# Two projections of the first block in three fp32r passes on rounded parts and rests

## What was changed

The input projection's last six slabs and the output projection's four go from the fp32 way to the three passes. `lat_hi`/`lat_lo` are the rounded part and the rest of the normalized input, `mix_hi`/`mix_lo` those of the mixed attention output. Rounded slabs get two places each (`in_at`, `out_at`), so slab n can be rounded only when slab n-2 has been used.

The places of the parts:

```diff
+        lat_hi, lat_lo = view(R, AT["big2"], KT, SEQ), view(R, AT["big2"] + SLAB, KT, SEQ)
+        mix_hi, mix_lo = view(R, AT["mid_a"], KT, SEQ), view(R, AT["big2"], KT, SEQ)
+        in_at, out_at = slabs_at("mid_a"), [AT["mid_v"] + SLAB, AT["big1"] + 3 * SLAB]
```

PE's list:

```diff
+            in_parts = dict(rest=lambda k: lat_lo[:, k, :], hi_at=in_at)
+            pe.wait_ge(*c.need(lo_ready, KT))
-            to_features(4, lat, SEQ, act_freed, begin=False, end=False)
+            to_features(4, lambda k: lat_hi[:, k, :], SEQ, act_freed, begin=False, end=False, **in_parts)
...
-            to_tokens(1, 256, LT, act_freed)
+            to_tokens(1, 256, LT, act_freed, parts=(lat_hi, lat_lo), hi_at=in_at)
             pe.wait_ge(*c.need(rot_done, 3))
...
-            to_tokens(1, 256, LT, act_freed)
+            to_tokens(1, 256, LT, act_freed, parts=(lat_hi, lat_lo), hi_at=in_at)
...
-            to_features(4, lambda k: mix1[:, k, :], SEQ, dve_freed, after=one_behind(hT, SEQ),
-                        first_rows=lambda: pe.wait_ge(*c.need(turned_freed)))
+            def later_mix(k):
+                if k >= KT - 4:
+                    pe.wait_ge(*c.need(turned_freed))
+            to_features(4, lambda k: mix_hi[:, k, :], SEQ, dve_freed, after=one_behind(hT, SEQ), rest=lambda k: mix_lo[:, k, :],
+                        hi_at=out_at, last_rows=later_mix)
```

ACT's list:

```diff
+            for k in range(KT):
+                act.wait_ge(*c.need(scaled))
+                act.activation(lat_hi[:, k, :], hT[:, k, 0:SEQ], ACT.Copy).then_inc(*c.made(hi_ready))
...
             for t in range(LT):
                 unload(v1[:, t:t + 1, 0:P], P)
+            for n in range(2):
+                round_slab(ins_of, n, in_at)
             for n in range(3):
                 head_roots(n)
             for j in range(6, 14):
                 unload_head(j)
+                if j in (7, 9, 11, 13):
+                    round_slab(ins_of, (j - 3) // 2, in_at)
...
+            for n in range(2):
+                round_slab(outs, n, out_at)
             for f in range(KT):
-                turned_to(mix1[:, f, :], SEQ, col("outa_norm_g", f) if f < 4 else col("outb_norm_g", f - 4))
+                turned_to(mix_hi[:, f, :], SEQ, col("outa_norm_g", f) if f < 4 else col("outb_norm_g", f - 4), hi_ready)
...
                 square_of_tile(k, hT, SEQ)
-                if k in (3, 5):
-                    round_slab(ups, k // 2 - 1, up_at)
+                if k in (1, 3):
+                    round_slab(outs, 2 + k // 2, out_at)
+                if k in (4, 5):
+                    round_slab(ups, k - 4, up_at)
```

DVE's list:

```diff
+            for k in range(KT):
+                rest_of(lat_lo[:, k, :], hT[:, k, 0:SEQ], lat_hi[:, k, :])
...
+            for f in range(KT):
+                rest_of_turned(mix_lo[:, f, :], mix_hi[:, f, :], col("outa_norm_g", f) if f < 4 else col("outb_norm_g", f - 4), SEQ)
```

POOL's list:

```diff
+            rests(range(first_slab["in"], first_slab["in"] + 6), in_at, body=6)
+            rests(range(first_slab["out"], first_slab["out"] + 4), out_at)
             rests(up_slabs, up_at, body=FFT, lo_at=(FFT // 2) * up_rest_at)
```

More of the change, by code:

```diff
@@ L547, in _ @@
             sp.dma_start(K[:, 3 * P:], const[:, 3 * P:]).then_inc(tables_loaded, 16)
+            first_slab["in"] = len(done)
             wide(w_in, 768, 6)
             load_mods(len(mods_of[0]))
+            first_slab["out"] = len(done)
             wide(w_out, 0, 4)
@@ L557, in _ @@
                     sp.dma_start(slot(s, KT, 256)[:, :, e * P:(e + 1) * P], w_up[:, :, c0:c0 + P]).then_inc(slot_loaded[s], 16)
-                booked((split_ready, j + 1), 2, (tile_ready, total[0] + 2 * (j + 1)))
+                booked((split_ready, 10 + j + 1), 2, (tile_ready, total[0] + 2 * (j + 1)))
             total[0] += 2 * FFT
@@ L944, in _ @@
                 head_squares(n)
-            to_tokens(1, 256, LT, act_freed)
+            to_tokens(1, 256, LT, act_freed, parts=(lat_hi, lat_lo), hi_at=in_at)
+            splits[0] = 0
             ring_end(act_freed)
@@ L1477, in head_roots @@
                                scale=1.0 / HD, bias=eps[:, 0:1]).then_inc(*c.made(head_rms))
+            ins_of = range(first_slab["in"], first_slab["in"] + 6)
+            for k in range(KT):
+                act.wait_ge(*c.need(scaled))
+                act.activation(lat_hi[:, k, :], hT[:, k, 0:SEQ], ACT.Copy).then_inc(*c.made(hi_ready))
             for j in range(4):
@@ L1545, in _ @@
             bank4[0] = 0
+            outs = range(first_slab["out"], first_slab["out"] + 4)
+            for n in range(2):
+                round_slab(outs, n, out_at)
             for f in range(KT):
-                turned_to(mix1[:, f, :], SEQ, col("outa_norm_g", f) if f < 4 else col("outb_norm_g", f - 4))
+                turned_to(mix_hi[:, f, :], SEQ, col("outa_norm_g", f) if f < 4 else col("outb_norm_g", f - 4), hi_ready)
             bank4[0] = 2 + KT
@@ L1560, in _ @@
             round_slab(ups, 2, up_at)
-            c.skip(lo_ready, KT)
+            c.skip(lo_ready, 2 * KT)
             tile0 = tile[0]
@@ L2206, in _ @@
                                          in1=PS[:, 4, 0:SEQ], op0=ALU.mult, op1=ALU.mult).then_inc(*c.made(scaled))
+            settle(scaled)
+            for k in range(KT):
+                rest_of(lat_lo[:, k, :], hT[:, k, 0:SEQ], lat_hi[:, k, :])
             dve.wait_ge(small_loaded, 16 * 9 * LAYERS)
@@ L2351, in _ @@
             scale_half(1)
+            bank4[0] = 0
+            for f in range(KT):
+                rest_of_turned(mix_lo[:, f, :], mix_hi[:, f, :], col("outa_norm_g", f) if f < 4 else col("outb_norm_g", f - 4), SEQ)
+            bank4[0] = 2 + KT
             for k in range(KT):
```

2 lines of the change are left out of this document (removed).

## The computation

```python
hn = rms_norm(x, norm1_g)
proj = hn @ w_in                      # 1024 x 2304
# split into qa 512, ka 128, va 128, qb 512, kb 512, vb 512
qa = apply_axial_rope(rms_norm(qa, qa_norm_g), tables)
ka = apply_axial_rope(rms_norm(ka, ka_norm_g), tables)
out_a = global_gqa_attention(qa, ka, va)
out_b = dilated_mixture_attention(rms_norm(qb, qb_norm_g), rms_norm(kb, kb_norm_g), vb)
mixed = jnp.concatenate([rms_norm(out_a, outa_norm_g), rms_norm(out_b, outb_norm_g)], axis=-1)
x = x + mixed @ w_out                 # 1024 x 1024
x = x + conv_ffn(rms_norm(x, norm2_g), w_up, conv_w, conv_b, w_down)
```

## The kernel as it stood

| | |
|---|---|
| median of 3 runs | 2472.6 us (2471.76 to 2477.47) |
| the profiled execution's own time | 2471.17 us |
| its span in the trace | 2469.4 us |
| mean granted TensorE clock | 0.991 |
| PE busy | 2394.9 us, 97% |
| PEld busy | 2046.2 us, 83% |
| DVE, ACT, POOL busy | 1094.9, 1064.4, 1602.8 us |
| input projection, attention, output projection | 18 to 96, 96 to 149, 150 to 181 us |

### One profiled run, no edit

How to read it: one execution, slowest core, us unless ns; L and a number is a source line. 1 busy time by engine, 2 the same in 40 slices (tenths; PEclk the granted TensorE clock), 3 DMA queues, 4 the chain that set the end, 5 groups by cost and what they waited for, 6 DMA issues and landing times.

```text
span 2469.4 us, 37289 instructions
## 1 busy us (share of the span) xinstructions
PE 2394.9 (97%) x14840; PEld 2046.2 (83%) x14840; DVE 1094.9 (44%) x2093; ACT 1064.4 (43%) x1971; POOL 1602.8 (65%) x1364
## 2 busy tenths in 40 slices
PE   8999999999999999999999999999998999989998
PEld 7779998896578888887888888888958888889997
DVE  4545513044755766657342112130375676773211
ACT  2346534114634767674032002042255666663643
POOL 1018874871074778778975888865406688887886
PEclk9999999999999999999999999999999999999999
DMA  7557543325724444435323333333363444474554
GB/s 219 183 175 192 164 126 119 102 86 209 268 74 130 120 120 119 128 104 187 96 75 103 88 100 103 87 98 106 119 228 112 128 130 131 112 191 157 171 204 136
DMA packets 379311, 339.42 MB, mean 137 GB/s; under 512 B 14448, under 2 KB 343698, under 8 KB 378130
## 3 DMA queue, kind: packets, MB, share of 16 engines
q1 hardware_dynamic: 361586, 298.80, 40.1%
q10 hardware_dynamic: 16992, 38.02, 5.4%
q0 software_dynamic: 576, 0.43, 0.2%
HBM read 329.62 MB, written 7.61 MB: 137 GB/s over the span
## 4 chain that ended last, share of the span: by engine, by line
PE 88%; POOL 4%; DVE 3%; issue 2%; ACT 2%; DMA 2%; SPq 0%; POOLq 0%; DVEq 0%; ACTq 0%
PE PS L750 41%; PE PS L1164 13%; PE PS L1173 5%; PE PS L808 5%; PE PS L1364 3%; POOL rounded L2809 3%; PE PS L773 3%; PE PS L1221 2%; PE PS L701 2%; PE PS L1080 1%; PE PS L1205 1%; PE PS L972 1%; PE PS L1282 1%; PE PS L1068 1%; DMA ring<-in_w_down_dram 1%
## 5 line engine op out<-in xcount | busy, mean ns | idle before, releaser
L2809 POOL TENSOR_TENSOR rounded<-ring,rounded 128x512 fp32r<-128x512 f32 (+1 forms) x872 | 1116.0, 1313 | 487.2 <-ACT rounded L1416 369.3
L750 PE MATMUL PS<-rounded 128*128 128x256 f32 (+1 forms) x6096 | 1045.2, 333 | 10.7 <-issue 4.9
L750 PEld LDWEIGHTS PS<-rounded 128*128 128x128 f32 x6096 | 927.0, 191 | 125.3 <-issue 8.5
L2832 POOL TENSOR_TENSOR rounded<-ring,constants 128x512 fp32r<-128x512 f32 x216 | 230.2, 1096 | 242.3 <-PE PS L750 119.3
L1164 PE MATMUL PS<-rounded 128*128 128x512 f32 (+1 forms) x1536 | 345.2, 381 | 2.0 <-DVE mid_a L2565 1.4
L1164 PEld LDWEIGHTS PS<-rounded 128*128 128x128 f32 x1536 | 273.3, 188 | 57.3 <-issue 6.0
L1416 ACT ACTIVATE rounded<-ring 128x2048 fp32r<-128x2048 f32 (+1 forms) x99 | 180.1, 1823 | 124.2 <-DMA ring<-in_w_mlp_dram 44.3
L2551 DVE SCALAR_TENSOR_TENSOR mid_a<-PS,V,mid_a 128x510 f32<-128x510 f32 (+3 forms) x256 | 182.8, 714 | 69.1 <-ACT mid_a L1750 62.2
L1173 PE MATMUL PS<-rounded 128*128 128x512 f32 (+1 forms) x768 | 140.8, 340 | 0.0
L2015 ACT ACTIVATE PS<-PS 128x512 f32<-128x512 f32 (+1 forms) x64 | 30.4, 476 | 251.7 <-DVE PS L2722 251.6
L1173 PEld LDWEIGHTS PS<-rounded 128*128 128x128 f32 x768 | 117.9, 189 | 18.1 <-issue 3.6
(11 more groups left out here) (282 smaller groups left out, 3056.3 us busy)
## 6 DMA issues: line engine op xcount, KB each, us to landing
ring<-in_w_mlp_dram SPq DMA_DIRECT2D x64, 1024.0 KB, 5.3
ring<-in_w_in_dram SPq DMA_DIRECT2D x56, 1024.0 KB, 5.5
ring<-in_ada_w_dram SPq DMA_DIRECT2D x48, 1024.0 KB, 5.3
ring<-in_w_in_dram SPq DMA_DIRECT2D x81, 512.0 KB, 4.2
ring<-in_w_up_dram SPq DMA_DIRECT2D x44, 512.0 KB, 5.2
big<-decay_sums ACTq DMA_DIRECT2D x40, 512.0 KB, 5.6
ring<-in_w_ssd_o_dram SPq DMA_DIRECT2D x16, 1024.0 KB, 5.8
ring<-in_w_out_dram SPq DMA_DIRECT2D x12, 1024.0 KB, 5.1
```

What stands on the lines that cost most here:

```text
L750: mm = pe.matmul(PS[:, b, 0:cols], w[:, k, m * P:(m + 1) * P], x(half * kt + k), start=(half == 0 and k == 0 and n_pass == 0), stop=(half ...
L2809: ins = pool.tensor_tensor(lo[:, r], raw[:, r], hi[:, r], ALU.subtract)
L2832: ins = pool.tensor_tensor(hi[:, r], raw[:, r], ones[:, 0:1].broadcast_to([P, 512]), ALU.mult)
```

## Timing with the edit

New time over old: 1.0042, so close to no change.

| | before | after |
|---|---|---|
| median of 15 runs each, the same chip | 2473.63 us (2469.24 to 2478.16) | 2484.16 us (2475.7 to 2490.45) |
| ratio | | 1.0042, 95% interval 1.0032 to 1.0053 |
| the profiled execution's span | 2469.4 us | 2487.1 us |
| PE busy | 2394.9 us, 97% | 2390.8 us, 96% |
| POOL busy | 1602.8 us | 1654.7 us |

The changed kernel is slower by 10.5 us, 0.42%. The lines of the code have moved: L750 is now L755 and L808 is L813 (the matmuls), L837 is L842 (sums of squares), L914 is L919, L959 is L967, L1401 and L1416 (roundings) are L1414 and L1429, L2099 is L2124, L2262 to L2265 are L2290 to L2293, L2294 is L2322, L2809 is L2841. Variants have small offsets of their own.

A forecast was written before the change was run, and what follows sets the result against it. PE was taken as the bound (88% of the chain), with DVE nearly as late behind the input projection. Input 8.0 plus output 4.1 gave +12.1 us on 2471.2, so 2483.3; range 2476 to 2490.

The forecast's parts named there:

- wait ahead of the first input slab: Input projection: PE begins at 52.85 instead of 48.00 us, waiting 4.85 for rounding and POOL's subtraction.
- clock behind it: After the first-slab wait of each projection PE runs at half clock: 1.5 us lost each, bounds 0 and 2.5.
- wait ahead of slab 3, ports in it: Input projection's third slab: PE waits 1.9 us for its split, plus 0.9 for POOL and DVE sharing ports.
- rotation beside POOL: DVE's rotation while POOL works on the sixth input slab: six two-operand operations lose 4.0 us, bounds 0 and 5.9.
- attention starts later: Behind the input projection: rotation ends 8.6 us later, DVE had 0.64 to spare, so attention starts 8.0 later.
- the norm's two TENSOR_SCALARs: Norm behind the output projection: two L2099 meet POOL splitting w_up slabs, costing 1.5 us, bounds 0 and 1.9.
- output projection in all: Output projection and its norm: +1.1 from waits less savings, 1.5 clock and 1.5 norm sum to 4.1 us.
- the port term: DVE operations with two SBUF operands slow beside busy POOL: 0.9 us at the third input slab, 4.0 in the rotation.
- everything behind moves along: Behind the output projection: the up projection's slabs keep their lead and all later work shifts by the same delay.
- the clock falls more often: Rival, chance 0.15: slab or norm waits bring two to four more falls at 1.5; +15 to +18, 2486 to 2489.
- the ports do not collide: Rival, chance 0.14: POOL's subtractions and DVE's operations miss each other; 0.9, 4.0 and 1.5 fall away: +5.7, 2477.
- it is faster by the two waits: Rival, chance 0.05: first split slabs ready when PE comes in both projections; 4.55 + 4.55 saved, 2462 us.

The follow-up runs named there:

- the repetition: The changed kernel, unedited, measured again on the same chip in the same rounds as the output projection alone: ratio to before 1.0060 (1.0046 to 1.0073).
- the wait filled: Changed kernel, with PE making unused matmuls while it waits for the first split slab of each projection: 2482.93 us, 1.0040 of before.
- the input part alone: Against before, only the input projection's six slabs go in three passes, the output projection stays in fp32: 2480.26 against 2474.01 us, 1.0028.
- the values in fp32: Changed kernel, but the input projection's last two slabs (the values) stay in fp32: 2483.38 against 2474.01 us for before, 1.0036.
- the last kernel: Against before, only the second to fourth of the input projection's last six slabs in three passes, with three places: 2464.65 against 2471.77 us, 0.9973.
- the output part alone: Against before, only the output projection goes in three passes, the input projection stays in fp32: 2471.72 against 2474.01 us, 0.9992; again 0.9991.

## Looking back

### Why the prediction was right

It said 2483.3 us, 0.43% over before, and slower with 0.8; measured were 2484.16 and 0.42%. That the two agree so closely is in part luck: the sum was +12.1 us, which is 0.49% of the execution that it was added to, and became 0.43% because it was compared with a median 1.4 us higher. Measured were 10.5 us, and 14.3 in the repetition. By its own steps:

| term | predicted | trace of after | an experiment's word |
|---|---|---|---|
| wait ahead of the first input slab | 4.85 | 4.65 | |
| clock behind it | 1.5 | 2.6 | 14.35 against 11.77 with the wait filled |
| wait ahead of slab 3, ports in it | 1.9 + 0.9 | 2.24 | 2.24 also with the input part alone |
| rotation beside POOL | 4.0 | 8.8 less 5.9: 2.9 | 0 with the values in fp32 |
| attention starts later | 8.0 | 7.5 | 7.5 with the input part alone |
| wait ahead of the output slabs | 4.75 | 4.7: 163.09 less 150.09 and 8.33 | |
| clock behind it | 1.5 | 1.0 | 7.04 against 6.02 with the wait filled |
| wait ahead of slab 3 | 0.9 | 0.87 | |
| the norm's two TENSOR_SCALARs | 1.5 | 1.59 less 0.48: 1.1 | |
| output projection in all | 4.1 | 10.8 less 7.5: 3.3; 5.0 in the repetition | 3.3 and 2.6 alone |

So up to the up projection the sum was 12.1 where the first trace says 10.8 and the second 13.9. The terms behind it missed in both directions. In the input projection the clock was sized 1.1 too low and the rotation 1.1 too high, which cancel; the port term in the third slab's wait was 0.6 too high; in the output projection the clock and the norm were 0.5 and 0.4 too high. The matmuls' own saving was right: the three covered slabs of the last kernel saved 3.45 us, 1.15 each against 1.14.

The port term is where rule and row had differed. The six operations of the rotation with two SBUF operands lost 0.5, 0.5, 1.0 and 1.0 us, and two nothing, while POOL's four pieces took 6.83 instead of 4.94. The Trainium skill, SBUF — State Buffer, section "SBUF: two separate sides", says the later of two such instructions blocks fully; by that up to 7 us had been possible, and the trace shows 2.9, since a DVE operation meets only what is left of a piece and two of the six met none: one started 0.1 us before POOL's first piece, the other 0.6 behind its last. So the trace agrees with the Trainium skill, and both engines pay; the 7 us were the upper end, with a whole piece met each time.

One step failed: "everything behind moves along". It does not. The norm of the second block gives about 3 us back, because before loses them there and the changed kernel does not. The down projection takes them again and more: from the up projection to the second block the changed kernel loses another 1.8 us in one trace and 0.8 in the other. The sum came out right partly because these about cancel; for the output part alone they do not, and my 3.4 us for it was wrong. The rival "the clock falls more often" was half right: in the rounds with the repetition the mean clock is 0.0025 lower, up to 6 us, not the 3.0 of the sum. The further falls lie in the down projection; in the second trace also in the attention, 6.8 us instead of 3.4, and behind the wait ahead of the third input slab, the very place that the rival named. That the ports do not collide is refuted by the values in fp32, and that it is faster by the two waits.

What stays open: whether moving the loading of instructions off these slabs would remove the late landings, in the second block and in the down projection, and what sets its place; how much of the changed kernel's loss behind the up projection is the clock's; and some 2 us of the output part's level result, whose two traces are 0.5 and 0.6 us longer than that of before while its medians are 1.8 and 2.3 shorter, about the width of the interval.

### What to carry to other kernels

In this kernel splitting a slab for cheaper passes was free only where another slab's work covered it and POOL's part fell where DVE was not on the critical path. Convert the slabs in the middle of a stretch, leave the first as cover and the last ones before a DVE-bound stretch as they were: three slabs so converted gave 0.27% where ten lost 0.42 to 0.60%. A wait that is taken from PE by handing the work to POOL earlier can come back in full on DVE.

### What was not expected of the hardware

- The same 1 MB slab in the same place was rounded 6.4 to 7.1 us behind its issue in four traces and 5.2 to 5.8 in ten, by kernel and not by execution. In the four, one of its sixteen parts was late, and one 16 KB load of instructions ran beside the transfer.
- Edits around 50 and 160 us changed the waits and the clock at 360 us, 0.19 against 1.77 and 2.13 us of waiting, in code that is the same; again one part of a slab was late beside such a load.
- The same wait of 2.24 us ahead of the same matmuls brought a fall of the clock in one of two executions of the changed kernel.
- Four TENSOR_SCALARs of 128x128 took 4.37 to 4.96 us beside POOL's subtractions that follow each other without a gap, and 0.87 or 0.88 alone.
